# A hybrid GLA and SSD decoder step: the order of the first rows' loads, of the narrow tile's products, and of the first fillers

## The chip, the cores and the metric

The kernel runs on 1 core of one Trainium2 chip. The metric is the device time of one execution in microseconds (us). Three executions of the kernel before took 1481.74, 1484.3 and 1485.28 us; their median is 1484.3 us. The profiled execution took 1481.29 us, of which the span from the first to the last instruction is 1479.6 us.

## The reference

Two layers, each `x <- x + RMSNorm_post(mixer(RMSNorm_pre(x)))`. Layer 0 mixes with gated linear attention (GLA), layer 1 with a Mamba-2 scan (SSD). A prompt group (16 meta rows and 1024 rows) and a sample group (8 rows with states of their own) go through the same weights.

```python
h = rmsnorm(x, pre_norm[i])            # x * rsqrt(mean(x*x) + eps) * weight, rows of 1024
proj = (h @ w_in)                      # GLA: q, k, v, r, and 16 columns g_low
log_alpha = log_sigmoid(g_low @ w_gate_up + b_gate) / 16
S, o = segmented_scan(gla_chunk_step, ...)   # chunked attention with decays, state S
o = rmsnorm(o) * w_norm * silu(r)
y = o @ w_out
x = x + rmsnorm(y, post_norm[i])
```

Everything is float32. The kernel keeps this precision by splitting each matmul operand into a high part (rounded for the fast matmul format) and a low part (the rest): high x high, high x low and low x high are summed, so one product of 1024 rows is 3 x 8 matmuls.

## The kernel before, in words

The 1048 rows are cut into nine steps: step 0 holds the 8 sample rows and 16 meta rows, steps 1 to 8 hold 128 prompt rows each. Steps 0 to 4 are group 0, steps 5 to 8 group 1. The heads are cut into four units. Work of a unit in a group has two sides that run beside each other: **pieces** (the norm's transposes and the input projection, which fill DRAM buffers `gq` and `sq`) and **steps of the mixer** (attention or scan, one per unit and step, which read those buffers back as `chunk`).

`Plan` writes one order of named tasks, and each engine walks through that order and issues its own share of each task, in order. `skeleton` lists the tasks of the mixer steps with `("fill", x)` between them; `fill_in` puts projection pieces at the fills. Between two marks (a mark stands where the first chunk of a unit in a group is loaded) the pieces due by the second mark are spread over the fills in proportion, so the rate is the pieces' cost by the sum of the fills. A projection piece has four parts of six matmuls (`PARTS`), and its cost is its columns / 128. The list `start` stands ahead of the first mixer step; `gla` is the list of each GLA step.

A norm piece is half a step: four transposes on PE, the high part of h copied out by ACT (`act_evac`, counted in `n_high`), the low part subtracted out by DVE (`dve_drain`, which also frees the PSUM bank: `wait_free(engine, i)` waits for the bank of piece i). PE uses three banks for pieces, so piece i waits for piece i - 3 to be free. Each group begins with its norm pieces; then comes the narrow tile (kind `low`: GLA's 16 gate columns, or SSD's 32 dt columns), the first product to read h. In layer 0, group 0 the norm pieces are 0 to 9, piece 10 transposes small constants (`consts`), and the narrow tile is pieces 11 and 12.

Weights come as raw tiles of 512 KB through a ring of three buffers. ACT rounds a tile to its high part (`W.high`, line 892), DVE subtracts the low part (`W.low`, line 908), and then the SP queue issues the load of the third next tile (`wload`).

For a norm, `load_norm` issues a step's rows on the SP queue and, with the first step of a group, `weight_run` loads the norm weight, broadcast to all partitions. ACT squares the rows (line 1074), POOL takes the root in three small operations (lines 1086 to 1092), DVE scales the rows by root and norm weight (`Rows.scale`, line 1103), PE transposes them (line 1139). In layer 0, group 0, DVE's order is: scale(0), scale(1), drain 0, scale(2), drains 1 and 2, scale(3), drains 3 and 4, the low part of the first weight, scale(4), drains 5 to 9.

Of the kernel before, what the change touches and what calls it, by code (L numbers as in the profile page):

```python
# [14 lines left out]
KT = D // P  # L15
# [32 lines left out]
GROUP_STEPS = [list(range(5)), list(range(5, STEPS))]  # L48
# [11 lines left out]
def step_cols(s):  # L60

    return (0, C0) if s == 0 else (C0 + P * (s - 1), P)
# [7 lines left out]
def group_of(s):  # L70
    return 0 if s < 5 else 1
# [49 lines left out]
class Plan:  # L121
# [73 lines left out]
    def skeleton(self):  # L195
# [3 lines left out]
        def stage(L, name, e, first_only=False):  # L199
            if 0 <= e < len(EVENTS):  # L200
# [22 lines left out]
                else:  # L223
# [12 lines left out]
        first = [("decay", 1), ("meta",), ("scan", 0), ("fill", 0.6), ("lows",), ("fill", 0.4), ("load", 2), ("lows",),  # L236
                 ("fill", 0.4), ("inputs", 1), ("products", -1), ("fill", 0.4), ("lows",), ("spread", 0),
                 ("fill", 0.1), ("sample", 0), ("fill", 0.5), ("weight", 0), ("fill", 0.3), ("lows",), ("sample", 1),
                 ("fill", 0.7)]
# [10 lines left out]
        def beside_samples(e, u, s, places, close=False):  # L250

            o = 5 * u + (4 if close else max(s - 1, 0))
            for name, *at in places:
# [17 lines left out]
                elif not (name == "products" and s == 1):  # L271
                    stage(1, name, o + at[0])

        start = [(0, ("load", 0)), (0, ("load", 1)), (0, ("values", 0)), (0, ("distance", 0)), (0, ("decay", 0)),
                 (0, ("scale", 0)), (0, ("v_out", 0)), (0, ("v_in", 0))]
        between = [(0, ("turn", 0)), ("fill", 0.5), (0, ("products", 0)), (1, ("load", 0)),
                   (0, ("r_add", -1)), (0, ("r_out", -1)), (0, ("r_in", 0)), ("fill", 0.8), (0, ("r_square", 0)), (1, ("load", 1)),
                   (1, ("decay", 0)), ("fill", 0.5), (1, ("inputs", 0)), ("fill", 0.8), (0, ("r_add", 0)),
# [3 lines left out]
        last = len(EVENTS) - 1  # L282
# [10 lines left out]
        for L, steps in enumerate((gla, ssd)):  # L293
            for e, (u, s) in enumerate(EVENTS):
                G = group_of(s)
# [95 lines left out]
    def part(self):  # L391
        order = self.order
        i, p = self.at
        piece = self.pieces[i]
        after_norm = i and self.pieces[i - 1].kind == "norm" and piece.kind != "norm"
        if p == 0:
            if i == 6:
                self.high(("in", 0))
                self.low_now()
            order.extend(self.early.get(i, []))  # L400
            if after_norm:
                self.lag(i - 1, ["evac", "drain"])
        order.append(("piece", i, p))
        if p == 0:
            if not after_norm:
                self.lag(i - 1, ["evac"])
            self.lags(i)
        if p == (1 if piece.parts > 1 else 0) and not after_norm:
            self.lag(i - 1, ["drain"])
        if piece.tile >= 0 and piece.tile + 1 < len(self.tiles):  # L410
            count = len(GROUP_CGS[piece.G])
            at = p + PARTS * (i - self.first_of[piece.tile])
            if at == 1:
                self.high(("in", piece.tile + 1))
            elif at == count + 1:
                self.low_now()
        self.at = (i, p + 1) if p + 1 < piece.parts else (i + 1, 0)
        if self.at[0] == len(self.pieces):
            self.lag(i, ["evac", "drain"])
            for q in range(i + 1, i + 5):  # L420
                self.lags(q)
# [377 lines left out]
class Weights:  # L799
# [57 lines left out]
    def part(self, i, part):  # L857
        kind, w = self.plan.weights[i]
        if kind == "in":
            return self.m["w"][:, w % 2, part, :, :]  # L860
        return self.out_tile(*w)[:, part, :]
# [52 lines left out]
class Rows:  # L914
# [67 lines left out]
    def load_norm(self, sp, L, s):  # L982
        d, G, (c, n) = self.d, group_of(s), step_cols(s)
        first = s == GROUP_STEPS[G][0]
        if L == 1:
            self.wait_layer(sp, 0, s)
            copies = self.stream(0, s)
        elif s == 0:
            copies = [(0, d["xs"][:, 0, :]), (NS, d["meta"])]
        else:  # L990
            copies = [(0, d["xp"][0, P * (s - 1):P * s, :])]
        if L == 0 and G == 1 and first:
            self.old_turned(sp)
        for p0, src in copies:
            sp.dma_start(self.m["y"][p0:p0 + src.shape[0], s, :], src).then_inc(self.n_in[s % 5], 16)
        if first and (L, G) != (0, 1):
            self.weight_run(sp, "n", L, G)

    def arrived(self, L, s):
# [367 lines left out]
class Pieces:  # L1367
# [92 lines left out]
    def pe_piece(self, pe, i, part):  # L1460
        p, bank = self.list[i], self.bank(i)
        if part == 0 and i >= 3:
            self.wait_free(pe, i - 3)
        if p.kind == "norm":
            last = self.rows.pe_turn(pe, p.L, p.j, p.g, bank)
        elif p.kind == "consts":
            last = self.consts.pe_turn(pe, bank)
        elif p.kind == "old":
            last = self.sizes.pe_old(pe, p.g, bank)
        elif p.kind == "head":  # L1470
            if p.j == 0:
                low = self.plan.low[(0, p.G)]
                for q in range(self.plan.first_of[low], self.plan.last_of[low] + 1):
                    self.wait_free(pe, q)
            last = self.gates.pe_head(pe, p.G, p.j, p.g, bank)
        elif p.kind == "sizes":
            last = self.sizes.pe_turn(pe, p.G, bank)
        elif p.kind == "columns":
            last = self.sizes.pe_columns(pe, bank)
        elif p.kind == "tail":  # L1480
            pe.wait_ge(self.packed, 6 * p.u + 2 * p.j + 2)
            for x in range(2):
                a = self.channel(p, 2 * p.j + x)
                last = pe.transpose(bank[0:11, x * P:(x + 1) * P], self.m["cvp"][:, a, :], self.m["ident"][:, :])
        else:
            if part == 0 and self.plan.first_of[p.tile] == i:
                if p.kind == "low":
                    self.wait_free(pe, i - 2)
                    self.wait_free(pe, i - 1)
                pe.wait_ge(self.W.w_hi, self.W.index[("in", p.tile)] + 1)  # L1490
            last = self.project(pe, p, part, bank, self.plan.first_of[p.tile] == i)
            if part < PARTS - 1:
                return
        last.then_inc(self.done, 1)

    def project(self, pe, p, part, bank, first):

        w, h = self.m["w"], self.m["h"]
        c, n = CGS[p.g]
        c -= GROUP_COL[p.G]  # L1500
        terms = [(0, b, k) for k in range(KT) for b in range(2)] + [(1, 0, k) for k in range(KT)]
        size = len(terms) // PARTS
        for i in range(part * size, (part + 1) * size):
            a, b, k = terms[i]
            if first and i == 2 * KT:
                pe.wait_ge(self.W.w_lo, self.W.index[("in", p.tile)] + 1)
            last = pe.matmul(bank[:, 0:n], w[:, p.tile % 2, a, k, :], h[:, b, k, c:c + n],  # L1507
                             start=(i == 0), stop=(i == len(terms) - 1))
        return last
# [1304 lines left out]
```

## Time and profile before

| what | value |
|---|---|
| median of 3 executions | 1484.3 us |
| profiled execution | 1481.29 us |
| its span | 1479.6 us |
| PE matmul busy | 1409.8 us, 95% of the span |
| DVE busy | 1164.4 us, 79% |
| ACT busy | 840.6 us, 57% |
| POOL busy | 234.6 us, 16% |
| mean granted TensorE clock | 0.988 of full speed |
| DRAM traffic | 245.77 MB, mean 166 GB/s |

PE, DVE, ACT and POOL are the TensorE matmul, VectorE, ScalarE and GpSimd engines; PEld is the weight load of TensorE; SPq is the queue on which SyncE issues DMAs. A share of the span is an average over stages with different limits.

### The profile page before, as it was taken

The numbers are of one execution on the slowest core, as the hardware profiler recorded it, in microseconds if no ns is written. First come the engines' busy times: TensorE is split into PE (matmuls) and PEld (weight loads), VectorE is DVE, ScalarE is ACT, GpSimd is POOL, SyncE is SP. The second block draws the span as 40 slices with busy tenths as digits, with TensorE's granted clock in tenths as the row PEclk, the third lists the DMA queues.
The fourth block names the chain that finished last, engine by engine and source line by source line (L and its number), as shares of the span: only waits on it lengthen the run. The fifth ranks groups of instructions, "written<-read, shape, count | busy, mean of one in ns | idle before, by whom it ended". The sixth has DMA issues, their size and how long they took to land. (4 is left out here: it accounts for less than half of the span.)

```text
span 1479.6 us, 31302 instructions
## 1 busy us (share of the span) xinstructions
PE 1409.8 (95%) x11554; PEld 1173.0 (79%) x11554; DVE 1164.4 (79%) x2591; ACT 840.6 (57%) x1877; POOL 234.6 (16%) x424
## 2 busy tenths in 40 slices
PE   6999999899999989999899999989999999999987
PEld 5889887667888769998888988867777777777765
DVE  4557697858877997898887898986879778588786
ACT  4746555466557455556675764653656455565553
POOL 5011111001422101012120220120013110000003
PEclk9999999999999999999999999999999999999999
DMA  6476556446586444458854753843584674555463
GB/s 197 124 229 178 156 162 207 123 158 189 143 211 195 122 139 130 125 122 228 272 140 151 242 153 117 251 124 102 168 251 142 178 199 120 183 163 158 139 188 65
DMA packets 283874, 245.77 MB, mean 166 GB/s; under 512 B 32664, under 2 KB 250876, under 8 KB 283052
## 3 DMA queue, kind: packets, MB, share of 16 engines
q1 hardware_dynamic: 273628, 209.36, 47.9%
q0 software_dynamic: 10096, 34.41, 8.8%
q8 instruction: 93, 1.52, 0.4%
q14 instruction: 57, 0.47, 0.1%
HBM read 183.02 MB, written 65.00 MB: 168 GB/s over the span
## 5 line engine op out<-in xcount | busy, mean ns | idle before, releaser
L1507 PE MATMUL bank<-h,w 128*128 128x268 f32 (+1 forms) x4752 | 830.0, 329 | 11.5 <-ACT w L892 4.2
L1507 PEld LDWEIGHTS bank<-h,w 128*128 128x128 f32 x4752 | 696.5, 190 | 87.8 <-issue 15.2
L908 DVE TENSOR_TENSOR w<-w_raw,w 128x1024 fp32r<-128x1024 f32 x132 | 161.0, 1220 | 45.3 <-ACT w L892 45.0
L877 PE MATMUL bank<-s_w_out,s_yt_hi 128*128 128x512 f32 (+2 forms) x544 | 168.0, 398 | 1.7 <-DVE s_ys L2625 1.0
L892 ACT ACTIVATE w<-w_raw 128x1024 fp32r<-128x1024 f32 x132 | 138.8, 1052 | 12.2 <-DMA w_raw<-in_ssd_w_in_dram 9.3
L1585 DVE SCALAR_TENSOR_TENSOR conv<-before_conv,cw,conv 128x260 f32<-128x260 f32 (+2 forms) x216 | 125.3, 580 | 4.3
L877 PEld LDWEIGHTS bank<-s_w_out,s_yt_hi 128*128 128x128 f32 (+2 forms) x544 | 95.9, 180 | 28.1 <-issue 2.2
L877 PE MATMUL bank<-g_w_out,g_ot_hi 128*128 128x512 f32 (+2 forms) x288 | 94.5, 416 | 0.8 <-DVE g_ot_lo L2143 0.8
L877 PE MATMUL bank<-s_w_out,s_yt_lo 128*128 128x512 f32 x240 | 94.7, 395 | 0.0
L2707 ACT ACTIVATE s_yt_hi<-bank 128x512 fp32r<-128x512 f32 (+1 forms) x36 | 20.1, 558 | 116.5 <-PE bank L2698 116.4
L2388 ACT ACTIVATE s_decay<-s_decay,t_ac 128x128 f32<-128x128 f32 (+1 forms) x288 | 85.6, 381 | 1.2
L1553 ACT ACTIVATE conv<-bank,cw 128x268 f32<-128x268 f32 (+1 forms) x72 | 45.9, 637 | 66.3 <-PE bank L1507 46.7
L1838 POOL TENSOR_SCALAR g_omean<-g_osum 128x1 f32<-128x1 f32 (+1 forms) x36 | 18.9, 526 | 362.0 <-ACT squares L2115 362.0
L2363 POOL TENSOR_SCALAR s_ymean<-s_ysum 128x1 f32<-128x1 f32 (+1 forms) x36 | 16.4, 456 | 362.3 <-ACT squares L2691 362.1
L2346 POOL DMA_DIRECT2D out_dram<-s_sample_state x32 | 25.1, 786 | 300.7 <-DVE s_sample_state L2500 300.7
L1657 DVE SCALAR_TENSOR_TENSOR stage<-stage,conv 128x268 f32<-128x268 f32 (+1 forms) x72 | 37.4, 519 | 37.5 <-ACT stage L1614 37.3
L877 PEld LDWEIGHTS bank<-g_w_out,g_ot_hi 128*128 128x128 f32 (+2 forms) x288 | 51.1, 180 | 16.1 <-DVE g_ot_lo L2143 1.5
L1926 ACT ACTIVATE g_vr_turned<-bank 128x512 f32<-128x512 f32 (+1 forms) x36 | 21.3, 591 | 68.2 <-PE bank L1914 68.2
L2588 PEld LDWEIGHTS bank<-s_xdt,s_decay 128*32 128x32 f32 (+1 forms) x2112 | 33.7, 109 | 27.8 <-issue 27.8
L1545 ACT ACTIVATE conv<-bank 128x268 f32<-128x268 f32 (+1 forms) x72 | 32.7, 454 | 39.8 <-PE bank L1507 39.4
L2200 DVE SCALAR_TENSOR_TENSOR y_acc<-bank,s_yrstd,y_acc 128x512 f32<-128x512 f32 (+1 forms) x54 | 39.3, 745 | 19.7 <-PE bank L877 19.6
L877 PEld LDWEIGHTS bank<-s_w_out,s_yt_lo 128*128 128x128 f32 x240 | 45.2, 188 | 10.6
(259 smaller groups left out, 2446.6 us busy)
## 6 DMA issues: line engine op xcount, KB each, us to landing
w_raw<-in_ssd_w_in_dram SPq DMA_DIRECT2D x80, 512.0 KB, 4.2
w_raw<-in_gla_w_in_dram SPq DMA_DIRECT2D x48, 512.0 KB, 4.5
s_decay<-kept_acd SPq DMA_DIRECT2D x32, 512.0 KB, 6.2
w_raw<-in_ssd_w_out_dram SPq DMA_DIRECT2D x30, 512.0 KB, 4.2
g_chunk<-kept_gq SPq DMA_DIRECT2D x32, 448.0 KB, 5.6
s_chunk<-kept_sq SPq DMA_DIRECT2D x32, 384.0 KB, 4.8
kept_sq<-stage SPq DMA_DIRECT2D x80, 134.0 KB, 4.5
kept_sq<-stage SPq DMA_DIRECT2D x40, 256.0 KB, 4.7
```

The costliest lines, as they stand in the source:

```text
L877: last = pe.matmul(bank[0:r, :], yt[a][:, k, 0:r], wo[:, b, 512 * half:512 * half + 512], start=(k + a + b == 0), stop=(k == tiles - 1 and ...
L892: act.activation(self.part(i, 0), self.raw(i), ACT.Copy).then_inc(self.w_hi, 1)
L908: dve.tensor_tensor(self.part(i, 1), self.raw(i), hi, ALU.subtract).then_inc(self.w_lo, 1)
L1507: last = pe.matmul(bank[:, 0:n], w[:, p.tile % 2, a, k, :], h[:, b, k, c:c + n], start=(i == 0), stop=(i == len(terms) - 1))
L1545: act.activation(self.work(i)[:, 0:n], bank[:, 0:n], ACT.Tanh, scale=0.5).then_inc(self.tanhed, 1)
L1553: act.activation(self.work(i)[:, 0:n], bank[:, 0:n], ACT.Identity, scale=m["cw"][:, 3, a:a + 1], bias=m["cw"][:, 4, a:a + 1])
L1585: return dve.scalar_tensor_tensor(out=u[:, off:n], in0=x[:, k:k + w], scalar=cw[:, k, a:a + 1], in1=u[:, off:n], op0=ALU.mult, op1=ALU.add)
L1657: dve.scalar_tensor_tensor(out=self.slot(i)[:, 0:n], in0=self.slot(i)[:, 0:n], scalar=1.0, in1=self.work(i)[:, 0:n], op0=ALU.add, op1=ALU. ...
L2200: return dve.scalar_tensor_tensor(out=y, in0=bank, scalar=rstd, in1=y, op0=ALU.mult, op1=ALU.add)
L2346: pool.dma_start(self.heads(self.d["ssm_sample"][0, b], u), self.t["ss"][:, i % SAMPLES, :, :]).then_inc(self.ss_out[i % SAMPLES], 16)
L2388: last = act.activation(L[0:n, r, :], L[0:n, r, :], ACT.Relu, scale=-1.0, bias=ac[0:n, s, h:h + 1])
L2588: last = pe.matmul(self.own(u, s)[rows, r * HD:(r + 1) * HD], G[0:n, r, rows], t["xdt"][0:n, r * HD:(r + 1) * HD], start=True, stop=True)
```

## The change

Four edits. (1) `load_norm`: in layer 0, group 0 the norm weight's load is issued behind the rows of step 1, not behind those of step 0. (2) `part`: the low part of the first weight tile (and the load behind it) is ordered ahead of piece 9, not of piece 6. (3) `pe_piece` and `project`: for every narrow tile the order of terms is high x high, low weight x high h, high weight x low h; at the start PE waits for the high parts of all norm pieces, and only ahead of the low h for the two pieces before it to be free; the wait for the low part of the weight stands ahead of the ninth matmul (before: the seventeenth). (4) `start`: a fill of 0.3 ahead of the first step's `values`, and one of 1.0 behind its `v_in`.

```diff
-        start = [(0, ("load", 0)), (0, ("load", 1)), (0, ("values", 0)), (0, ("distance", 0)), (0, ("decay", 0)),
-                 (0, ("scale", 0)), (0, ("v_out", 0)), (0, ("v_in", 0))]
+        start = [(0, ("load", 0)), (0, ("load", 1)), ("fill", 0.3), (0, ("values", 0)), (0, ("distance", 0)),
+                 (0, ("decay", 0)), (0, ("scale", 0)), (0, ("v_out", 0)), (0, ("v_in", 0)), ("fill", 1.0)]
...
             if i == 6:
                 self.high(("in", 0))
+            elif i == 9:
                 self.low_now()
...
-        if first and (L, G) != (0, 1):
+        if s == (1 if (L, G) == (0, 0) else GROUP_STEPS[G][0]) and (L, G) != (0, 1):
             self.weight_run(sp, "n", L, G)
...
                 if p.kind == "low":
-                    self.wait_free(pe, i - 2)
-                    self.wait_free(pe, i - 1)
+                    pe.wait_ge(self.n_high, max(n for q, n in self.norms.items() if q < i) + 1)
                 pe.wait_ge(self.W.w_hi, self.W.index[("in", p.tile)] + 1)
...
+        if p.kind == "low":
+            terms = [(a, b, k) for a, b in ((0, 0), (1, 0), (0, 1)) for k in range(KT)]
+        else:
+            terms = [(0, b, k) for k in range(KT) for b in range(2)] + [(1, 0, k) for k in range(KT)]
+        low_at = KT if p.kind == "low" else 2 * KT
...
-            if first and i == 2 * KT:
+            if first and p.kind == "low" and i == 2 * KT:
+                self.wait_free(pe, q - 2)
+                self.wait_free(pe, q - 1)
+            if first and i == low_at:
                 pe.wait_ge(self.W.w_lo, self.W.index[("in", p.tile)] + 1)
```

## Rows read from the trace of the kernel before

**Rows 1.** The page: busy us, share of the span and instructions of each engine.

```profile
PE 1409.8 (95%) x11554; PEld 1173.0 (79%) x11554; DVE 1164.4 (79%) x2591; ACT 840.6 (57%) x1877; POOL 234.6 (16%) x424
```

**Rows 2.** Timeline of PE: start, us, work, count, [idle before <- releaser].

```profile
23.17 14.49 PE L1507 MATMUL bank<-h,w 128*128 128x268 f32 x96 [0.95 <-ACT cw L795]
...
75.46 6.21 PE L1507 MATMUL bank<-h,w 128*128 128x268 f32 x48
82.78 0.61 PE L1914 MATMUL bank<-ident,g_chunk 128*24 128x128 f32 x4 [1.11 <-DMA g_chunk<-kept_gq]
85.79 0.28 PE L1939 MATMUL bank<-ident,g_k_first 128*24 128x128 f32 x1 [2.41 <-DVE g_k_first L1899]
...
86.36 4.01 PE L1507 MATMUL bank<-h,w 128*128 128x268 f32 x18
```

**Rows 3.** Windows of 1 us: engines' busy time, granted clock, DMA share, GB/s.

```profile
28.00:29.00 1.00, 1.00 (x7) 1.00 (x7) 0.00 (x0) 0.16 (x1) 0.81 (x4) 0.71 0.53 153
...
86.00:87.00 1.00, 1.00 (x14) 0.96 (x14) 1.00 (x7) 0.83 (x3) 0.00 (x0) 0.80 0.55 131
...
90.00:91.00 1.00, 1.00 (x12) 0.44 (x12) 0.00 (x0) 0.00 (x0) 0.00 (x0) 0.99 1.12 341
```

**Rows 4.** DMA issues of 0 to 2.2 us: KB each, us from issue to landing.

```profile
norm_weight<-in_pre_norm_dram SPq DMA_DIRECT2D x1, 512.0 KB, 4.4
y_acc<-in_x_prompt_dram SPq DMA_DIRECT2D x1, 512.0 KB, 5.4
```

**Rows 5.** Timeline of all engines, 1 to 23 us: the norm of the first rows.

```profile
1.65 0.41 SPq L980 DMA_DIRECT2D norm_weight<-in_pre_norm_dram  x1
...
7.57 0.63 ACT L1074 ACTIVATE squares<-y_acc 128x512 f32<-128x512 f32 x1 [2.56 <-DMA y_acc<-in_x_prompt_dram]
...
9.12 0.19 POOL L1086 TENSOR_TENSOR stats<-stats 128x1 f32<-128x1 f32 x1 [2.88 <-ACT squares L1074]
...
10.33 1.28 DVE L1103 SCALAR_TENSOR_TENSOR y_acc<-y_acc,stats,norm_weight 128x1024 f32<-128x1024 f32 x1 [2.70 <-POOL stats L1092]
...
10.70 0.97 POOL L1086 TENSOR_TENSOR stats<-stats 128x1 f32<-128x1 f32 x1 [0.46 <-ACT squares L1074]
...
12.69 1.29 DVE L1103 SCALAR_TENSOR_TENSOR y_acc<-y_acc,stats,norm_weight 128x1024 f32<-128x1024 f32 x1 [0.91 <-POOL stats L1092]
...
17.16 1.22 DVE L908 TENSOR_TENSOR w<-w_raw,w 128x1024 fp32r<-128x1024 f32 x1
...
21.56 1.29 DVE L1565 TENSOR_TENSOR h<-bank,h 128x512 fp32r<-128x512 f32 x2 [0.19 <-ACT h L1517]
```

**Rows 6.** Timeline, 284 to 286 and 544 to 547 us: two other narrow tiles.

```profile
284.68 0.68 DVE L1565 TENSOR_TENSOR h<-bank,h 128x512 fp32r<-128x512 f32 x1
...
285.63 5.81 PE L1507 MATMUL bank<-h,w 128*128 128x512 f32 x24 [1.30 <-DVE h L1565]
...
544.06 1.88 DVE L1565 TENSOR_TENSOR h<-bank,h 128x512 fp32r<-128x512 f32 x3
...
546.20 2.46 PE L1507 MATMUL bank<-h,w 128*128 128x268 f32 x18 [0.91 <-DVE h L1565]
```

**Rows 7.** Timeline, 85 to 116 us: steps 0 and 1 of attention.

```profile
85.64 0.17 DVE L1901 COPY g_q_masked<-g_q_inter 128x8 f32<-128x8 f32 x1
...
100.09 0.33 SPq L855 DMA_DIRECT2D w_raw<-in_gla_w_out_dram  x1
...
102.70 1.23 DVE L1890 TENSOR_TENSOR g_decays<-g_decays,g_chunk 128x1024 f32<-128x1024 f32 x1
...
107.56 0.27 PE L1942 MATMUL bank<-ident,g_decays 128*128 128x128 f32 x1
...
108.52 1.15 ACT L901 ACTIVATE g_w_out<-w_raw,wn 128x1024 fp32r<-128x1024 f32 x1 [1.90 <-DMA w_raw<-in_gla_w_out_dram]
...
113.64 0.73 DVE L2021 COPY g_attn<-g_near_attn 32x32 f32<-32x32 f32 x4
...
115.76 0.59 PE L2097 MATMUL bank<-g_vr_turned,g_attn 128*128 128x256 f32 x2
```

More of the change, by code:

```diff
@@ L1487, in pe_piece @@
                 if p.kind == "low":
-                    self.wait_free(pe, i - 2)
-                    self.wait_free(pe, i - 1)
+                    pe.wait_ge(self.n_high, max(n for q, n in self.norms.items() if q < i) + 1)
                 pe.wait_ge(self.W.w_hi, self.W.index[("in", p.tile)] + 1)
-            last = self.project(pe, p, part, bank, self.plan.first_of[p.tile] == i)
+            last = self.project(pe, i, part, bank, self.plan.first_of[p.tile] == i)
             if part < PARTS - 1:
@@ L1494, in pe_piece, with project @@
         last.then_inc(self.done, 1)
-    def project(self, pe, p, part, bank, first):
-        w, h = self.m["w"], self.m["h"]
+    def project(self, pe, q, part, bank, first):
+        p, w, h = self.list[q], self.m["w"], self.m["h"]
         c, n = CGS[p.g]
         c -= GROUP_COL[p.G]
-        terms = [(0, b, k) for k in range(KT) for b in range(2)] + [(1, 0, k) for k in range(KT)]
+        if p.kind == "low":
[3 more added lines that the diff above has]
+        low_at = KT if p.kind == "low" else 2 * KT
         size = len(terms) // PARTS
```

## The prediction, made before the changed kernel was run

> **What bounds the kernel now.** I read the page first: PE computes for 95% of the span and no other engine for more than 79% [rows 1]. So the time is PE's work plus PE's pauses, and a change of order can only shorten a pause or a stretch in which PE runs slowly. I then read PE's timeline from its start and looked at each pause near an edited line. The first 24 us hold the norm of the first rows, with little for PE; from 23.17 PE runs projections with hardly a gap until 82.8, where the first attention step begins: it waits 1.11 us for the first chunk and 2.41 us for DVE [rows 2]. The narrow tiles of two later groups begin with pauses of 1.30 and 0.91 us [rows 6].
>
> The pace of the matmuls tells the second loss. At full clock 48 matmuls of 268 columns take 6.21 us, 0.129 us each. The 18 behind the pauses at 82.8 and 85.8 take 4.01 us, 0.223 each, and the first 96 take 14.49 us where 96 x 0.129 = 12.4 [rows 2]. The windows say why: the granted clock falls to half in 86 to 87 and is back at 90.0; after the start it comes back inside 28 to 29 (mean 0.71, so at 28.4) [rows 3]. These are TensorE's two levels, 1.2 and 2.4 GHz. Both slow stretches follow pauses, and cost 4.01 - 18 x 0.129 = 1.69 us and 14.49 - 12.4 = 2.1 us.
>
> **The start (edits 1 to 3).** Here the chain runs rows, ACT squares, POOL root, DVE scale, PE transposes, and DVE's low parts of h. From 12.69 on DVE hardly pauses until its last two drains end at 21.56 + 1.29 = 22.85 [rows 5]. PE's narrow tile needs three things from it: a free bank (drain 8, at 22.2), drain 9 (22.85), and the constants' copy on ACT, which came last: PE started at 23.17 [rows 2].
>
> Edit 3 takes the last two out of the way: they are wanted only ahead of the 17th matmul, 16 x 0.129 = 2.1 us later. What stays is the high parts on ACT and the bank of piece 8. With nothing else changed PE would start just behind drain 8, at 22.3: 0.87 us gained.
>
> Edit 1 swaps two transfers. The norm weight was issued at 1.65 and landed 4.4 us later, at 6.05; step 1's rows landed at 7.5 and ACT began on them at 7.57 [rows 4, 5]. Swapped, I put the rows at 6.1 and the weight at 7.5. ACT's squares of step 1 come 1.4 us earlier; but scale(0) now waits for the weight, until 7.55, and holds DVE for about 1.28 us, until 8.8. That meets POOL's root of step 1, which would start at 7.7. The trace shows what such a meeting costs: alone, POOL's first small operation takes 0.19 us; beside DVE's scale of 10.33 it takes 0.97 and ends 0.06 us behind it [rows 5]. So root 1 ends near 9.75 and scale(1) starts at 9.8, not 10.33: 0.5 us of the 1.4 is left. The later rows' order does not change; scale(2) gains about 0.6 us in the same way (12.05 for 12.69).
>
> Beside that finding stands a rule that the Trainium skill has on the page SBUF — State Buffer, "Who interferes with whom": a DVE instruction with two SBUF inputs blocks a GpSimd instruction that reads SBUF until it ends. By it alone, taken for scale(0) against all three POOL operations, edit 1 would give those 0.5 us and not 1.4; the trace agrees with the rule (0.97 against 0.19).
>
> Edit 2 takes 1.22 us of DVE [rows 5] from ahead of scale(4) to ahead of drain 8. It is still ahead of what PE now waits for, so it brings nothing by itself but an earlier transpose of step 4, which closes DVE's last pause of 0.19 us. The load queued behind it on SP (the fourth weight) goes some 2 us later; ACT wants that tile only near 39, so its cover is over 10 us. ACT's casts are not moved. Together drain 8 ends at 22.2 - 0.19 - about 0.2 = 21.85 (0.2 is what I count of scale(2)'s 0.6: scale(3) waits for root 3, which meets scale(2) in the same way) and PE starts at 21.95: 1.2 us gained. Ends: 0 if the late norm weight costs what edit 3 frees, 0.87 + 1.46 = 2.3 if the whole swap passes through.
>
> The clock at the start: PE now begins at 21.95 at half pace. If this slow stretch cost no more than the one at 86.36, 2.1 - 1.69 = 0.4 us would be saved; if the clock still came back at 28.4, the earlier 1.2 us would be run at 0.58 of the pace (0.129/0.223) and 0.5 us of them lost. I take 0. For the second case speaks a sentence of the Trainium skill, TensorE: Matmul & The Clock Gate, Part 1: the monitor's window does not reset with the kernel. By it the sum would differ by some 0.5 from run to run; one trace cannot show it.
>
> **The other narrow tiles (edit 3).** At 285.63 PE waited 1.30 us for DVE's last low part, which stood at 284.68 behind other DVE work; at 546.20 it waited 0.91 us [rows 6]. Now the bank that it waits for was drained three pieces earlier, and 16 matmuls pass ahead of the low h: 16 x 5.81/24 = 3.9 us in the first, 2.1 in the second, more than DVE is late. Both pauses go: 2.2 us. Their weight's low part is wanted 8 matmuls earlier, but is made one tile ahead. The fourth narrow tile shows no pause and gives 0. Lower end: 1.0, if what follows (DVE is busy there) is late instead.
>
> **The first attention step (edit 4).** Between the marks 29.3 units of pieces stand at fills of 10.2 in all; with 1.3 more the rate falls from 2.87 to 2.55. A part costs 268/128/4 = 0.523. So 0.3 x 2.55 = 0.76 puts 2 parts ahead of `values`, and 1.3 x 2.55 = 3.31 puts 7 in all: 5 more behind `v_in`. A part is 6 matmuls, 0.77 us; 2 parts fill 81.7 to 83.2, over the wait of 1.11, and `values` moves from 82.78 to 83.2. DVE had k ready at 85.8 [rows 7]; with `values` 0.44 later and ACT's next weight cast (1.05 us, in the moved parts) ahead, I put it at 86.1. PE is through its 5 parts at 87.45 and finds it ready. Both pauses go, 3.52 us, and with them the slow stretch: 1.69 us. The cast's raw tile was loaded long before; the stores and the load of the moved parts go on SP behind `v_in`, and the load waits for the weight's low part on DVE, which now stands (1.2 us) ahead of distance(1).
>
> The work is only moved: between attend and keys the 8 parts of steps 0 and 1 become 7, ahead of attend(0) 2 become 1, so the attention's own chains have less cover. I followed them in the new order. Keys of step 1: PE came at 107.56, DVE was ready at 102.70 + 1.23 = 103.93, 3.6 us of room; PE now comes at 105.2, DVE at 102.2. Attend of step 1 is the narrowest: PE at 115.76, DVE ready at 113.64 + 0.73 = 114.37, 1.4 us of room [rows 7]. PE will come some 3 us earlier. DVE's time there was set by an output weight that was issued at 100.09 and kept ACT waiting until 108.52. Its load stands behind a low part that DVE will make near 96.3, so it is issued some 3.6 us earlier, and the room stays near 1.9 us if it takes the same 8.4 us to land. For small slips (1 us at one chain) I take off 0.5: 5.2 - 0.5 = 4.7. Ends: 0 and 5.2.
>
> **Sum.** 1.2 + 0 + 2.2 + 4.7 = 8.1 us. Behind 120 every wait hangs on other work of the kernel, not on a fixed moment, so the gain should reach the end. Against the profiled execution: 1481.29 - 8.1 = 1473.2. That execution was 3.0 us below the median of the runs shown, so for the median I predict 1484.3 - 8.1 = 1476.2 us. About 0.3%, 4.5 us, is what a measurement of this kernel can tell from no change.
>
> **Rivals.** (a) The attention chain takes the 4.7 back: the pause moves from step 0 to attend(1) and its neighbours. For it: the thinnest room is 1.4 us and the fills get thinner. Against it: the load that set it goes earlier. Then 1.2 + 2.2 = 3.4 stay: 1480.9. (b) The late norm weight spoils the start (it lands after 8.5, or POOL is held twice): the 1.2 of the start are gone, 6.9 stay: 1477.4. For it: scale(0) was waiting for its root only, now for a transfer; against it: DVE, not the rows, sets the later part. (c) Slower: the two weights around the first output tile change places in the ring of three, because the moved parts reach the eleventh projection tile first. The first output weight is then loaded behind a low part of DVE's at 87.3, not at 78.21, and ACT's next cast stands ahead of decay(2). If that transfer is not there when ACT comes to it (near 98.3), ACT, DVE and PE stand in turn, at each of the first four steps. From over 2.0 us a step (8.1/4) the change loses; at 2.7, with the clock falling again once (1.7), it ends at 1484.3 - 8.1 + 10.8 + 1.7 = 1488.7. Against it: 11 us for a transfer that took 8.4 at the worst.
>
> **Chances.** Forecast 0.62 (its own range 1473 to 1478.5), (a) 0.20, (b) 0.14, (c) 0.04. The range 1471.8 to 1480.9 holds the forecast's best end (all 5.2 at the step, 2.3 and 0.4 at the start, 2.2: 10.1, so 1474.2, less 2.4 for the spread of the runs) and reaches (a). Faster by over 0.3% means under 1479.8: nearly all of the forecast (0.59) and of (b) (0.13), under half of (a) (0.08): 0.80. Same: 0.16. Slower: 0.04.
>
> **What would show it.** In the changed kernel's trace: PE's first narrow tile starts near 22, with DVE's drain as releaser; POOL's operation of step 1 takes about 1 us; no idle at 285 and 546 ahead of the narrow tiles; 42 matmuls around the first `values`, no pause of over 0.5 us and full clock from 29 to 120. The prediction is wrong if PE waits at attend(1) or for a weight cast between 85 and 120, or if the start is not before 22.5.

## The result and the profile after

| kernel, submission | median us (lowest to highest, runs) | before beside it | ratio, 95% interval |
|---|---|---|---|
| changed, first runs | 1472.09 (1471.84 to 1473.36, 4) | 1483.02 (4 runs) | 0.9924 [0.9912, 0.9935] |
| changed, run again (e11) | 1471.94 (1469.4 to 1473.39, 4) | 1483.81 (17 runs) | 0.9919 [0.9906, 0.9933] |

The change makes the kernel faster by 10.9 us, and by 11.9 us when run again; 1476.2 with a gain of 8.1 was forecast. The time lies inside the range given (1471.8 to 1480.9), near its lower end. Between the two profiled executions (1481.29 and 1473.36 us) the gain is 7.9.

The page of the changed kernel, to be held against [rows 1]: the same 11554 matmuls, 1.3 us less PE work, in a span 8.0 us shorter. So it is pauses that went, with some half-clock time.

```profile
span 1471.6 us, 31302 instructions
PE 1408.5 (96%) x11554; PEld 1173.3 (80%) x11554; DVE 1164.2 (79%) x2591; ACT 839.9 (57%) x1877; POOL 235.6 (16%) x424
```

Line numbers after the change are one higher up to the piece code and seven higher behind it: the projections' L1507 is L1514 now, `values` L1914 is L1921, the low parts' L1565 is L1572. PE's timeline of the changed kernel answers to [rows 2]: the narrow tile starts at 21.47 where it started at 23.17, with no idle noted (drain 8 on DVE ends at 21.41 and PE's own transposes of the constants at 21.45); ahead of the four transposes of `values` (81.00), and ahead of the one for `g_k_first` (85.15), neither 1.11 nor 2.41 us of idle is left. Two parts more stand ahead of `values` (60 matmuls for 48), five behind it (30).

```profile
20.44 1.01 PE L787 MATMUL bank<-ident,states 24*128 24x24 f32 x8
21.47 14.26 PE L1514 MATMUL bank<-h,w 128*128 128x268 f32 x96
...
73.49 7.68 PE L1514 MATMUL bank<-h,w 128*128 128x268 f32 x60
81.00 0.60 PE L1921 MATMUL bank<-ident,g_chunk 128*24 128x128 f32 x4
81.36 3.95 PE L1514 MATMUL bank<-h,w 128*128 128x268 f32 x30
85.15 0.27 PE L1946 MATMUL bank<-ident,g_k_first 128*24 128x128 f32 x1
```

The windows (columns as in [rows 3]) show no half clock where 0.80 stood: 10 or more matmuls in each 1 us, granted clock 1.00.

```profile
84.00:85.00 1.00, 1.00 (x10) 1.00 (x9) 1.00 (x2) 0.00 (x0) 0.00 (x0) 1.00 0.51 205
...
86.00:87.00 1.00, 1.00 (x10) 1.00 (x10) 0.97 (x6) 0.27 (x2) 0.00 (x0) 1.00 1.17 344
```

The start, all engines, answers to [rows 5]. ACT has step 1's rows at 5.87 (7.57 before). DVE's scale(0) now waits 3.77 us for the norm weight. POOL's last operation of root 1 starts 0.27 us behind scale(0) and takes 1.42 us. scale(1) starts at 9.50 (10.33 before), scale(4) at 16.61 (18.30), and the first weight's low part stands at 19.60.

```profile
5.87 0.63 ACT L1075 ACTIVATE squares<-y_acc 128x512 f32<-128x512 f32 x1 [1.07 <-DMA y_acc<-in_x_prompt_dram]
...
7.71 1.27 DVE L1104 SCALAR_TENSOR_TENSOR y_acc<-y_acc,stats,norm_weight 24x1024 f32<-24x1024 f32 x1 [3.77 <-DMA norm_weight<-in_pre_norm_dram]
7.98 1.42 POOL L1093 TENSOR_TENSOR stats<-stats,power 128x1 f32<-128x1 f32 x1
...
9.50 1.28 DVE L1104 SCALAR_TENSOR_TENSOR y_acc<-y_acc,stats,norm_weight 128x1024 f32<-128x1024 f32 x1 [0.52 <-POOL stats L1093]
...
16.61 1.28 DVE L1104 SCALAR_TENSOR_TENSOR y_acc<-y_acc,stats,norm_weight 128x1024 f32<-128x1024 f32 x1
17.80 1.88 DVE L1572 TENSOR_TENSOR h<-bank,h 128x512 fp32r<-128x512 f32 x3
...
19.60 1.21 DVE L909 TENSOR_TENSOR w<-w_raw,w 128x1024 fp32r<-128x1024 f32 x1
20.73 1.28 DVE L1572 TENSOR_TENSOR h<-bank,h 128x512 fp32r<-128x512 f32 x2
```

The two other narrow tiles, to be held against [rows 6], start with no idle (1.30 and 0.91 before); attend of step 1, the thinnest chain, has none either.

```profile
110.63 0.59 PE L2104 MATMUL bank<-g_vr_turned,g_attn 128*128 128x256 f32 x2
...
277.65 5.81 PE L1514 MATMUL bank<-h,w 128*128 128x512 f32 x24
...
537.97 2.48 PE L1514 MATMUL bank<-h,w 128*128 128x268 f32 x18
```

To see where the time went I set each PE instruction of one profile against the same instruction of the other, and took the difference of their starts ("lead"). The changed kernel leads by 1.97 us at 40, 7.35 from 143 on (ahead of that its projections stand in another order), 7.97 at 285 and ends 7.8 ahead. Its steps at the edited places are 1.97 (start), 5.38 (step 0), 1.54 and 1.1 (narrow tiles): 10.0. The other 2.2 are lost and won at places with no edit: in the changed kernel the clock is half at 244.8 and for twice as long at 698.8, in the kernel before at 615.7. Some such stretches come in one execution and not in another (the repeat of the changed kernel, e11, also falls at 244.8, but for half as long at 698.7). I take this to be why the pair of profiles and the medians differ by 3 to 4 us; the other executions left no trace that would show it.

### The profile page after: what moved, and what is told of

Its sections match the earlier page's. It is cut to its first block and busy times, and to the rows that moved or that the text cites. A ratio compares the mean times of both kernels' runs of the same rounds, so it can differ in the third digit from the quotient of the medians.

```text
span 1471.6 us, 31302 instructions
## 1 busy us (share of the span) xinstructions
PE 1408.5 (96%) x11554; PEld 1173.3 (80%) x11554; DVE 1164.2 (79%) x2591; ACT 839.9 (57%) x1877; POOL 235.6 (16%) x424
## 5 line engine op out<-in xcount | busy, mean ns | idle before, releaser
L1514 PE MATMUL bank<-h,w 128*128 128x268 f32 (+1 forms) x4752 | 829.1, 328 | 8.7 <-ACT w L893 3.6
L1514 PEld LDWEIGHTS bank<-h,w 128*128 128x128 f32 x4752 | 695.2, 190 | 85.0 <-issue 12.1
```

## The experiments

Each was timed over 5 rounds beside the kernel before. "Start" is the start of the first narrow tile; "96" is the time from there to the start of the 97th projection (some 1.0 us of it are four other matmuls); "pauses" are those ahead of `values` and `g_k_first` at step 0. The last three columns are of the one profiled execution. The ratio is not that of the two medians: its gain can lie 1 us above theirs (e1: 6.2 and 4.95).

| kernel | median us, runs | ratio, 95% interval | start | 96 | pauses |
|---|---|---|---|---|---|
| before (first profile) | 1484.06, 26; 1483.33, 11; 1483.81, 17 | | 23.17 | 15.52 | 1.11, 2.41 |
| e1: edit 4 | 1479.11, 8 | 0.9958 [0.9943, 0.9973] | 23.98 | 14.68 | none |
| e2: edit 3 | 1481.73, 12 | 0.9977 [0.9966, 0.9989] | 23.11 | 14.66 | 1.08, 2.41 |
| e3: edits 1, 2 | 1481.65, 12 | 0.9982 [0.9967, 0.9998] | 22.06 | 14.41 | 1.02, 2.40 |
| e4: edits 1 to 3 | 1477.83, 7 | 0.9954 [0.9937, 0.997] | 21.06 | 14.47 | 0.80, 2.40 |
| changed | 1472.09, 4 | 0.9924 [0.9912, 0.9935] | 21.47 | 15.28 | none |
| e5: changed, no edit 1 | 1474.1, 5 | 0.994 [0.9928, 0.9952] | 21.94 | 14.63 | none |
| e6: changed, no edit 2 | 1474.7, 5 | 0.9939 [0.9927, 0.9951] | 22.20 | 14.42 | 0.37, none |
| e7: changed, fill 0.3 alone | 1478.37, 5 | 0.9958 [0.9945, 0.997] | 21.20 | 13.12 | none, 2.40 |
| e8: changed, fill 1.0 alone | 1475.67, 6 | 0.9939 [0.9924, 0.9954] | 21.19 | 15.12 | 0.97, none |
| e9: changed, warmed | 1472.71, 5 | 0.9926 [0.9914, 0.9938] | 21.13 | 13.11 | none |
| e10: changed, warmed early | 1473.88, 6 | 0.9936 [0.992, 0.9952] | 21.14 | 14.46 | none |
| e11: changed, again | 1471.94, 4 | 0.9919 [0.9906, 0.9933] | 21.06 | 13.11 | none |
| e12: before, warmed | 1484.02, 11 | 1.0006 [0.9997, 1.0015] | 23.78 | 13.08 | 1.38, 2.41 |

**e1_fill**: edit 4 alone.

```diff
-        start = [(0, ("load", 0)), (0, ("load", 1)), (0, ("values", 0)), (0, ("distance", 0)), (0, ("decay", 0)),
-                 (0, ("scale", 0)), (0, ("v_out", 0)), (0, ("v_in", 0))]
+        start = [(0, ("load", 0)), (0, ("load", 1)), ("fill", 0.3), (0, ("values", 0)), (0, ("distance", 0)),
+                 (0, ("decay", 0)), (0, ("scale", 0)), (0, ("v_out", 0)), (0, ("v_in", 0)), ("fill", 1.0)]
```

> Edit 4 alone on the kernel before. Theory T (each edit takes away its own pause and the slow stretch behind it, and the gains add up): the start and the narrow tiles stay as before (narrow tile of the first group at 23.17, waits of 1.30 and 0.91 us at the two later tiles); behind the first four attention steps every instruction stands 5.4 us earlier; ratio to before about 0.9964. Theory F (the forecast's sizes hold, and what the medians show beyond 8.1 us is where slow stretches of TensorE fell in these runs): 4.7 us, 0.9968. Theory A (the attention chain takes it back at attend(1)): under 1.5 us.

Its lead over the kernel before is 0.04 us at the start and 5.24 from 143: edit 4 gives its 5.2, the slips that I had taken off (0.5) aren't there, and nothing takes it back at attend(1). By medians 4.95. The ratio's interval holds both theory T and theory F; theory A lies outside. At its start stands what the first profile of before did not show. DVE's timeline ahead of the last two drains:

```profile
19.39 1.88 DVE L1565 TENSOR_TENSOR h<-bank,h 128x512 fp32r<-128x512 f32 x3
21.91 0.69 DVE L1565 TENSOR_TENSOR h<-bank,h 128x512 fp32r<-128x512 f32 x1 [0.64 <-ACT h L1517]
22.76 0.69 DVE L1565 TENSOR_TENSOR h<-bank,h 128x512 fp32r<-128x512 f32 x1 [0.16 <-ACT h L1517]
```

DVE pauses 0.64 + 0.16 us, where [rows 5] has 0.19. PE's timeline of the same kernel says why: step 4's eight transposes run at half pace, 0.25 us each, and the constants behind them too.

```profile
20.12 1.97 PE L1139 MATMUL bank<-ident,y_acc 128*128 128x128 f32 x8 [1.56 <-DVE h L1565]
22.02 1.01 PE L786 MATMUL bank<-ident,states 24*128 24x24 f32 x8
```

In the profile of before PE was at full clock from 18.3 to 21.8, by the granted clock. Among the four profiles with the old place of the low part and no added transposes it was the odd one: e1, e2 and e6 show 0.64 and 0.16.

**e2_terms**: edit 3 alone.

```diff
-                    self.wait_free(pe, i - 2)
-                    self.wait_free(pe, i - 1)
+                    pe.wait_ge(self.n_high, max(n for q, n in self.norms.items() if q < i) + 1)
...
+            terms = [(a, b, k) for a, b in ((0, 0), (1, 0), (0, 1)) for k in range(KT)]
```

> Edit 3 alone (order of terms and waits of the narrow tiles). T: the first narrow tile starts about 22.3, behind the drain of piece 8, 0.9 us earlier; at the two later tiles the waits of 1.30 and 0.91 go and the gain there is 1.5 and 1.1 (what the changed kernel shows against before); together 3.5 us, ratio 0.9976. F: 0.87 + 2.2 = 3.1 us. If the low weight is now late (wanted eight matmuls earlier), a wait for DVE's line 908 shows ahead of the ninth matmul of a narrow tile and the gain is under 2.

Start 23.11 against e1's 23.98: 0.87, the forecast's number, but not by the forecast's path. Drain 8 ends at 22.74, and the narrow tile doesn't start behind it: PE's own transposes of the constants, at half pace, fill the time until then. Against the profile of before the start is 0.06 us earlier, not 0.9.

```profile
20.27 1.97 PE L1139 MATMUL bank<-ident,y_acc 128*128 128x128 f32 x8 [1.56 <-DVE h L1571]
22.16 1.01 PE L786 MATMUL bank<-ident,states 24*128 24x24 f32 x8
23.11 3.27 PE L1513 MATMUL bank<-h,w 128*128 128x268 f32 x13
```

The later narrow tiles start with no idle (283.43 and 545.09), and no wait for the low weight shows. The pauses of step 0 stay. By medians the gain is 2.3, by the ratio 3.4, which tells nothing between T (3.5) and F (3.1).

**e3_rows**: edits 1 and 2 alone.

```diff
+            elif i == 9:
                 self.low_now()
...
-        if first and (L, G) != (0, 1):
+        if s == (1 if (L, G) == (0, 0) else GROUP_STEPS[G][0]) and (L, G) != (0, 1):
```

> Edits 1 and 2 alone (norm weight behind step 1's rows, first low weight later), the narrow tile as before. T: scale(1) starts near 9.5 instead of 10.33, DVE's drains end about 0.8 us earlier, and PE's narrow tile, still behind the constants' copy, about 1.0 us earlier (22.2); ratio 0.9993. F: 0.3 us, because the late norm weight holds POOL. If the rows' order is worth nothing without edit 3: 0, start at 23.1.

Start 22.06 (T: 22.2) against 23.98: these two edits bring 1.9 us against e1, 1.1 against the profile of before, though PE still waits for the constants' copy on ACT. The forecast gave them 0.3. In its profile part is lost again at step 0, where the clock stays at half for longer (6.9 us, until 89.9, for 3.4; its lead falls from 2.22 to 1.13); by medians 2.4 stay.

**e4_no_fill**: edits 1 to 3, `start` as before.

```diff
-        start = [(0, ("load", 0)), (0, ("load", 1)), ("fill", 0.3), (0, ("values", 0)), (0, ("distance", 0)),
-                 (0, ("decay", 0)), (0, ("scale", 0)), (0, ("v_out", 0)), (0, ("v_in", 0)), ("fill", 1.0)]
+        start = [(0, ("load", 0)), (0, ("load", 1)), (0, ("values", 0)), (0, ("distance", 0)), (0, ("decay", 0)),
+                 (0, ("scale", 0)), (0, ("v_out", 0)), (0, ("v_in", 0))]
```

> Edits 1 to 3 without edit 4. T: start 1.97 us earlier, later tiles 2.7, together 4.6 us, ratio 0.9969; the pauses of 1.1 and 2.4 us at the first attention step and the slow stretch behind them are as before. F: 1.2 + 2.2 = 3.4 us, 0.9977.

Start 21.06. By medians 6.2, more than T's 4.6 (0.9969, just inside the interval) and F's 3.4 (0.9977, outside it): the excess over the forecast stands with edits 1 to 3. With e1's 4.95 that is 11.2: by medians the two halves add up to the gain of the whole (10.9 and 11.9). By the ratios they are 6.2 + 6.8 = 13.0 against 11.3 and 12.0, which the intervals (some 2 us to either side of each) allow.

**e5_no_swap** and **e6_low_early**: the changed kernel without edit 1, and without edit 2.

```diff
-        if s == (1 if (L, G) == (0, 0) else GROUP_STEPS[G][0]) and (L, G) != (0, 1):
+        if first and (L, G) != (0, 1):
```

> The change without edit 1: the norm weight goes ahead of step 1's rows again; edits 2 to 4 stay. Theory T (the rows' swap passes through to PE nearly whole, as the 1.9 us between the starts of e3_rows and e1_fill say, 22.06 against 23.98): the narrow tile starts 1.0 us or more behind the changed kernel's 21.47, at 22.5 to 23.1, scale(1) on DVE at 10.3 again, and the time is 1.2 to 2 us above the changed kernel's, near 1473.7. Theory F (the forecast's size: POOL held by scale(0) leaves 0.3 to 0.5 of the swap): the narrow tile at 21.8 to 22.0, the time 0.3 to 0.5 above, near 1472.5. Both: no pause over 0.5 us between 60 and 125 us.

```diff
-            elif i == 9:
                 self.low_now()
```

> The change without edit 2: the low part of the first weight stands ahead of piece 6 on DVE again; edits 1, 3 and 4 stay. The forecast says that edit 2 brings about 0.2 us by itself: the narrow tile at 21.5 to 21.8 (21.47 in the changed kernel), the time within 0.5 us of the changed kernel's. Rival: edit 2 is what lets the rows' swap through (scale(4) no longer behind 1.2 us of low part): the narrow tile at 22.4 or later, and the time 1 us or more above.

In e5 the start, 21.94, is where theory F put it and the time, 1474.1, nearer to theory T's; in e6 the start, 22.20, lies between the forecast and the rival, and the time is the rival's. DVE's timeline of e5: no pause ahead of the last two drains, since the low part now stands where the pause was.

```profile
18.27 1.88 DVE L1572 TENSOR_TENSOR h<-bank,h 128x512 fp32r<-128x512 f32 x3
20.07 1.22 DVE L909 TENSOR_TENSOR w<-w_raw,w 128x1024 fp32r<-128x1024 f32 x1
21.20 1.28 DVE L1572 TENSOR_TENSOR h<-bank,h 128x512 fp32r<-128x512 f32 x2
```

And of e6: the pause is back.

```profile
18.62 1.88 DVE L1571 TENSOR_TENSOR h<-bank,h 128x512 fp32r<-128x512 f32 x3
21.14 0.69 DVE L1571 TENSOR_TENSOR h<-bank,h 128x512 fp32r<-128x512 f32 x1 [0.64 <-ACT h L1523]
```

Drain 8, which frees the bank, ends at 22.60 and 22.74 with neither edit (e1, e2), at 21.89 with edit 2 and not edit 1 (e5), at 21.84 with edit 1 and not edit 2 (e6), and at 21.00 to 21.41 with both (the changed kernel, its repeat, e3, e4, e7, e8, e9, e10). So against e1 and e2 edit 1 brings 0.8 to 0.9 us, edit 2 0.7 to 0.85, and both 1.2 to 1.7. Two other profiles have neither edit: before, with PE at full clock there (22.25), and e12, where step 1's rows came 0.5 us later (23.08). Each of these kernels has one profile, the changed one two, so a part of these differences can be the spread of executions. The starts follow: 21.94 and 22.20 against 21.06 to 21.47. What an early scale(1) gains is not all kept: in e4, e7 and e3 it starts at 8.65 to 8.72, half a us ahead of e8, e9 and e11 (9.10 to 9.23), but DVE's next drain waits 0.41 to 0.49 us for ACT, and drain 8 ends no earlier. In times e5 and e6 lie 2.0 to 2.8 us above the changed kernel, more than these 0.5 to 1.1; the intervals of the ratios (each about 1.8 us to either side) don't settle whether that is more than the spread.

**e7_fill_a** and **e8_fill_b**: the changed kernel with one of the two fills.

```diff
-                 (0, ("decay", 0)), (0, ("scale", 0)), (0, ("v_out", 0)), (0, ("v_in", 0)), ("fill", 1.0)]
+                 (0, ("decay", 0)), (0, ("scale", 0)), (0, ("v_out", 0)), (0, ("v_in", 0))]
```

> The change with the fill of 0.3 alone, without the fill of 1.0 behind v_in. Theory T (each pause is filled by its own fill): no wait ahead of values(0), the wait for DVE's g_k_first at step 0 stays at 2.0 to 2.9 us, and behind it PE runs about 18 matmuls at half clock; the time is 3.5 to 4.7 us above the changed kernel's, near 1476.2. Rival (the first wait alone makes the slow stretch): the wait of 2.4 us stays but PE stays at full clock, and the time is 2.4 us above, near 1474.5.

```diff
-        start = [(0, ("load", 0)), (0, ("load", 1)), ("fill", 0.3), (0, ("values", 0)), (0, ("distance", 0)),
+        start = [(0, ("load", 0)), (0, ("load", 1)), (0, ("values", 0)), (0, ("distance", 0)),
```

> The change with the fill of 1.0 alone, without the fill of 0.3 ahead of values(0). Theory T: the wait of 1.1 us for the first chunk stays, the one for g_k_first goes, and one wait of 1.1 us does not make the granted clock fall: the time is 1.0 to 1.3 us above the changed kernel's, near 1473.2. Rival (the wait at 82 alone makes the slow stretch): the clock falls behind it and the time is 2.8 us above, near 1474.9.

PE's timeline of e7: only the second pause is there.

```profile
78.57 0.60 PE L1921 MATMUL bank<-ident,g_chunk 128*24 128x128 f32 x4
81.57 0.35 PE L1946 MATMUL bank<-ident,g_k_first 128*24 128x128 f32 x1 [2.40 <-DVE g_k_first L1906]
```

Its windows, one of them: half clock, 6 matmuls in 1 us.

```profile
83.00:84.00 1.00, 1.00 (x6) 1.00 (x6) 0.86 (x6) 0.77 (x1) 0.00 (x0) 0.50 1.00 393
```

PE's timeline of e8: only the first pause.

```profile
80.21 0.61 PE L1921 MATMUL bank<-ident,g_chunk 128*24 128x128 f32 x4 [0.97 <-DMA g_chunk<-kept_gq]
80.58 3.95 PE L1514 MATMUL bank<-h,w 128*128 128x268 f32 x30
```

And the same window: full clock.

```profile
83.00:84.00 1.00, 1.00 (x11) 1.00 (x9) 0.97 (x7) 0.61 (x2) 0.00 (x0) 1.00 0.93 115
```

Theory T's mechanism holds for both: each fill takes its own pause, and the clock falls with the pause of 2.4 us, not with the first. In all fourteen profiles it fell here in the six with the pause of 2.4 (before, e2, e3, e4, e7, e12), between 0.5 us ahead of the pause's end and 0.8 us behind it, and in none of the eight without. The times lie above the changed kernel by 6.3 (e7; 3.5 to 4.7 expected) and 3.6 us (e8; 1.0 to 1.3 expected). The order is as expected, both sizes are missed. By the lead, step 0 itself gives 1.44 us in e7 and 3.53 in e8 where the changed kernel has 5.38: 3.9 less, as T says, and 1.85 less. In e8 0.46 of that is a wait of PE at attend(1), at 111.25, for DVE's `g_attn`: rival (a) in small. What the times lost beyond step 0 I can't say; e8's six runs reach from 1470.18 to 1477.35.

**e9_warm**, **e10_warm_early** and **e12_before_warm** ask whether the half clock at the start is worth taking away. PE transposes ident into a bank that nobody reads, in its idle time; e10 has `{0: 24}` alone, e12 is the kernel before with the lines of e9.

```diff
         if p.kind == "norm":
+            for _ in range({0: 24, 2: 2, 4: 2, 6: 3, 8: 1}.get(i, 0)):
+                pe.transpose(self.m["banks"][7][:, 0:P], self.m["ident"][:, :], self.m["ident"][:, :])
             last = self.rows.pe_turn(pe, p.L, p.j, p.g, bank)
```

> The changed kernel with 32 transposes of ident into a bank of the mixer that nobody reads, on PE's idle time of the norm: 24 ahead of piece 0 (it idles until 9.13 us there), 2, 2, 3 and 1 ahead of pieces 2, 4, 6 and 8. Theory H (the start is run at half clock because PE stood before it, and that is an open 2 us): the first 96 projections take 12.4 to 13.2 us (15.28 in the changed kernel, 13.12 in e7_fill_a), the norm's eight transposes 1.25 us instead of 1.97, and the time is 1.5 to 3 us below the changed kernel's of the same call. Rival N (the clock at the start is a draw that PE's earlier work doesn't move): the 96 take 14.4 to 15.3 as in seven of the runs so far, and the time is within 1 us of the changed kernel's.

> As e9_warm, with the 24 transposes ahead of piece 0 alone. Theory H, if early work is enough: the same gain as e9_warm. If PE's pauses of 0.4 to 0.8 us between the pieces take the clock back: 14.4 to 15.3 us for the first 96 projections, and the time within 1 us of the changed kernel's.

> The kernel before with the same 32 transposes. Theory H: DVE's pause ahead of its last two drains shrinks from 0.64 + 0.16 us (as in e1_fill and e2_terms, where PE's transposes of step 4 run at half pace) to about 0.2, as in the profile of before, where the clock was full from 18.3 to 21.8; the narrow tile starts at 23.0 to 23.3, its 96 projections take 12.4 to 13.2, and the time is 1.5 to 3 us below the kernel before. Rival N: start at 23.2 to 24.0, 14.4 to 15.5 for the 96, and no gain.

In e9 the clock is back at full when the narrow tile starts: 13.11 us for the 96, as H said, and a lead of 2.5 us at 40 over the first profile of the changed kernel. In e10 it falls again behind the 24 transposes, and the 96 take 14.46, as its second case said; its time, 1.9 us above e11 (six runs, 1471.3 to 1479.1), misses the "within 1 us". But the time of e9 is that of the changed kernel within 0.8 us, and e12 gains nothing either: N is right on the time. The repeat of the changed kernel shows why a profile misleads here: without a dummy its 96 also took 13.11.

In e12 the transposes of step 4 run at full pace (1.09 us for 1.97), and DVE's pause is 0.29 us, not 0.80:

```profile
20.22 1.88 DVE L1567 TENSOR_TENSOR h<-bank,h 128x512 fp32r<-128x512 f32 x3
22.39 1.29 DVE L1567 TENSOR_TENSOR h<-bank,h 128x512 fp32r<-128x512 f32 x2 [0.29 <-ACT h L1519]
```

So the pause that edit 2 fills depends on PE's clock at the start, and the 0.19 of the first profile was what it is at full clock. (The narrow tile of e12 still starts late, at 23.78, because step 1's rows came late: ACT's first square of them stands at 8.10, 7.57 in the profile of before.)

**e11_after_again**: the changed kernel itself; no edit.

> The changed kernel itself, beside the others and more runs of the kernel before. The forecast's sum was 8.1 us, the four runs so far say 10.9. Theory T (the terms of the start and of step 0 were too small; together 10 to 12): ratio 0.9915 to 0.9935. Theory F (the sum of 8.1 holds and the four runs were low draws): ratio 0.994 to 0.9955. The first 96 projections take 13 to 15.5 us, the narrow tile starts at 21.0 to 21.5.

0.9919 [0.9906, 0.9933]: theory T; 8.1 us (0.9945) lies outside the interval. Its profile took 1469.4 us, and its lead over before is 4.5 at 40 (2.4 of it pace) and 9.8 from 143: again 5.3 for step 0.

No version tried is faster than the changed kernel.

## Why the prediction was right in kind and too small

**What held.** Every edit did its work where it was said to. Edit 3 alone gave 0.87 us at the start (e2 against e1; that the number is the forecast's is luck, as PE stood behind its own transposes there and not behind drain 8), the two later narrow tiles lost their pauses (2.2 forecast; 1.54 + 1.1 = 2.6 by the lead), both pauses of step 0 went, and the half clock with them. POOL was held once by scale(0). Rival (a) falls: PE has no idle of over 0.3 us from 60 to 181, attend(1) included; only with the fill of 1.0 alone (e8) does attend(1) wait, 0.46 us. The sign of no pause over 0.5 us between 29 and 120 was set too hard: pauses of 0.64 and 0.65 stand at 51.92 and 59.85, and at 53.87 and 61.82 before. DVE's drain as releaser shows in the repeat (0.60 us of idle); in the first profile PE's own transposes end just then. Rival (b) falls: scale(0) starts at 7.71, not after 8.5, and the start is earlier. Rival (c) falls by the same timeline: no wait for a weight cast between 85 and 120.

**The step that failed** is the start: "Together drain 8 ends at 22.2 - 0.19 - about 0.2 = 21.85 ... and PE starts at 21.95: 1.2 us gained". Against the old order with PE at half pace at the start (e1: drain 8 at 22.60, PE at 23.98) the changed kernel's drain 8 ends at 21.0 to 21.4 and PE starts at 21.06 to 21.47: 2.5 to 2.9 us. Against the profile that the forecast was worked out on (drain 8 at 22.25, PE at 23.17) it is 1.7 and 2.1. All three of its terms were too small.

- Edit 2: I gave it 0.19 us, the pause in [rows 5]. That pause is PE's transposes seen from DVE, and it was read in an execution where they ran at full clock; at half clock it is 0.80, and the edit brings 0.7 to 0.85 (e1 and e2 to e5). I had read the half clock only from 23 us on [rows 2, 3], and did not ask at which clock the rows ahead of it had run.
- Edit 1: I put step 1's rows at 6.1 us and scale(1) at 9.8. The rows were there at 5.13 to 5.87 (ACT's first square of step 1), and scale(1) came at 8.65 to 9.50. POOL's root meets scale(0) with its third operation (the second in e6), not its first, and the meeting is a race between two transfers: where the third started behind scale(0) (7.98 against 7.71; in e11 7.47 against 7.31) it took 1.42 and 1.53 us, where it started ahead of it (e7, 7.23 against 7.52) or with it (e4, 7.46 against 7.43) 0.55. With edit 2 in place edit 1 is worth 0.5 to 0.9 us at drain 8.
- Edit 3: I gave it 0.87, PE's wait behind drain 8 as one execution had it (23.17 against 22.25). With the constants at half pace that wait is 1.38 us in e1; in the changed kernel, its repeat and e4 0.06 of it is left. So edit 3 is worth 1.3 when drain 8 comes early enough, and edits 1 and 2 together add 1.2 to 1.6 at drain 8.

**Smaller sizes.** At step 0 the forecast took 0.5 off for slips; e1's lead shows none: 5.2 to 5.4 instead of 4.7. The sum from these rows is 2.5 to 2.9 + 2.6 + 5.3 = 10.4 to 10.8, against 10.9 and 11.9 by medians; the ratio of the last has an interval of 9.9 to 13.9. The first term is the start alone: by 40 us the pace of the first projections has made leads over e1 of 1.9 (first profile), 3.1 (e4) and 4.5 (e11) out of it, and what of that is in the medians is not shown. Of the 4.1 us between 1476.2 and 1472.09, 1.3 are no error of the sum: before ran at 1483.02 beside the change, not at 1484.3. The 7.9 of the two first profiles, so near to 8.1, is a coincidence: the changed kernel lost 2.2 us there at places that no edit touches.

**Two slips of reading.** The mean of 0.71 in [rows 3] puts the clock's return at 28.6, not 28.4; nothing in the sum hangs on it. "Hardly a gap" from 23.17 to 82.8 passes over the two pauses of 0.64 us above, which no edit touches.

**Left open.** Where half-clock stretches fall behind 240 us, and what an edit at the start does to their number. The leads of e3 (2.22 at 40, ending 3.4 behind) and of e12 (1.83, ending 3.5 behind) show that over 5 us can go this way in one execution, 1.1 and 1.5 of them at step 0. It was not tried to hold them still.

**The clock at the start.** The forecast took 0 for it, with a bound of 0.5 to either side, and cited the Trainium skill, TensorE: Matmul & The Clock Gate, Part 1 (the window does not reset with the kernel) for a difference from run to run. The runs agree that it differs, and by more: 15.28 and 13.11 us for the same 96 in two executions of the changed kernel. That the window is the reason, no run shows. In the medians e9 and e12 show nothing of it.

## What to carry to other kernels

Before a pause is priced from one profile, ask at which clock the engine ahead of it ran: a pause of 0.19 us at full clock was 0.80 in three of four profiles, and the edit that filled it was worth about four times its row. A chain's edits on one engine are to be followed to the instruction that the next engine waits for: two that freed DVE of 0.7 to 0.9 us each gave 1.2 to 1.7 there, and half a us won at scale(1) was lost again at a drain behind it. Filling a pause of over 2 us on TensorE with work that is there anyway gave half as much again (5.24 us for pauses of 3.52), as the clock did not fall with it.

## What the runs showed of the hardware

- In these traces the granted clock has no record ahead of its first change. These windows of the changed kernel (columns as above) read 1.00 while 6 or 7 matmuls of 268 columns pass in 1 us, which is half pace.

```profile
23.00:24.00 1.00, 1.00 (x6) 1.00 (x6) 0.77 (x1) 0.20 (x1) 1.00 (x3) 1.00 1.14 335
24.00:25.00 1.00, 1.00 (x7) 1.00 (x6) 0.56 (x1) 0.00 (x0) 1.00 (x1) 1.00 0.44 121
```

The repeat of the same kernel, same stretch, also reads 1.00, with 10 and 11 matmuls: the pace tells the two apart, the clock's column doesn't.

```profile
23.00:24.00 1.00, 1.00 (x10) 1.00 (x9) 0.46 (x1) 0.00 (x0) 1.00 (x3) 1.00 0.89 248
24.00:25.00 1.00, 1.00 (x11) 1.00 (x9) 0.00 (x0) 0.38 (x1) 1.00 (x3) 1.00 0.45 101
```

- Behind the same pause of 2.4 us the slow stretch had no one price. By the leads, e3 lost 1.1 us there to the kernel before, and e12 1.5 (0.3 of them in a longer first pause): the granted clock stayed at half for 6.9 us in both, for 3.4 in the kernel before.
